# Expert routing: weight remainders on GpSimd, dots spread over the routing stretches, blocks and gate loads placed later

### Which function is being tuned?

```python
def peer_ffn(xn, wq, keys, u_tab, v_tab):       # D 1024, 8 heads, 128 x 128 experts, top 16
    q = (xb @ wq).reshape(C, 8, 2, 64)
    s = einsum('chpd,hpnd->chpn', q, keys)
    sv, si = top_k(s, 16)                        # per head and half
    cand = sv[:, :, 0, :, None] + sv[:, :, 1, None, :]
    cidx = si[:, :, 0, :, None] * 128 + si[:, :, 1, None, :]
    top_s, sel = top_k(cand.reshape(C, 8, 256), 16)
    eidx = take_along_axis(cidx.reshape(C, 8, 256), sel)
    g = softmax(top_s)
    act = gelu(einsum('chkd,cd->chk', u_tab[eidx], xb))
    return einsum('chk,chkd->cd', g * act, v_tab[eidx])
```

### What was edited?

For the 15 u tiles that go with each routing, GpSimd makes the remainder instead of VectorE, by a new function `split_one`, which waits for the tile before. In the last three routings GpSimd issues a gather after each remainder (in the first of them four at once after the third), and VectorE takes a dot at each of the 15 points where it made remainders. Beside the blocks VectorE still makes the remainders, but takes a dot only at every second block (`PACE`); behind the blocks it takes one dot per tile, not two. 80 instead of 76 dots come before the v tiles (`EARLY`), so 11 of them behind the blocks where there were 28. Each one-hot block is one u tile later on TensorE. The first gate load is issued two tiles earlier, and the second one among the v tiles, not together with the first.

```diff
+    def split_one(self, eng, n):
+        c, x = self.tiles[n].shape[1], n % self.SLOTS
+        eng.wait_ge(self.split, n)
+        eng.wait_ge(self.rounded, n + 1)
+        eng.tensor_tensor(self.lo[:, x, 0:c], self.buf[:, x, 0:c], self.hi[:, x, 0:c].bitcast(F32),
+                          ALU.subtract).then_inc(self.split, 1)
+        self.n_split = max(self.n_split, n + 1)
+        self.splitter = eng
...
-EARLY = 76
+EARLY = 80
+PACE = 2
+HEAD = 2
...
-                block_tile[START[r] + TURN + 1 + i] = b
+                block_tile[START[r] + TURN + 2 + i] = b
...
-                    if c == NK - 6:
+                    if c == NK - 8:
                         for i in range(2):
                             sp.wait_ge(g_stored[i], 16 * len(range(i, n_slices, 2)))
-                        for q in range(2):
-                            load_gates(q)
+                        load_gates(0)
+                    if c == NK - 6:
                         for n in range(AS):
...
                 for n in range(AS, NK):
                     load_act(n)
+                    if n == AS + 1:
+                        load_gates(1)
...
-                pool.wait_ge(spread, n_spread)
-                for s in range(2 * STEPS):
+                fetched_to = 0
+                for r in range(ST):
+                    for n in range(Q_WEIGHTS):
+                        lin.ring.split_one(pool, U0 + START[r] + n + 2)
+                        if r == 1 and n == HEAD:
+                            pool.wait_ge(spread, n_spread)
+                            for s in range(ROWS):
+                                fetch(s, t["peer_u"])
+                            fetched_to = ROWS
+                        if r and (r > 1 or n > HEAD):
+                            fetch(fetched_to, t["peer_u"])
+                            fetched_to += 1
+                    if r:
+                        more = sum(b % PACE == 0 for b in of_route[r])
+                        for s in range(fetched_to, fetched_to + more):
+                            fetch(s, t["peer_u"])
+                        fetched_to += more
+                for s in range(fetched_to, 2 * STEPS):
                     fetch(s, t["peer_u"] if s < STEPS else t["peer_v"])
...
-                    lin.ring.split_to(dve, U0 + min(ahead[0] + 2, NK))
+                    lin.ring.split_one(dve, U0 + ahead[0] + 1)
...
+                def beside(r):
+
+                    if r:
+                        early()
+
...
-                            weights()
+                            beside(r)
...
+                    ahead[0] += Q_WEIGHTS
                     for b in of_route[r]:
                         weights()
                         hots(b)
-                        if r:
+                        if r and b % PACE == 0:
                             early()
...
                 while ahead[0] < NK - 2:
                     weights()
-                    for _ in range(2):
-                        early()
+                    early()
```

More of the change, by code:

```diff
@@ L295, in split_to, with split_one @@
         self.feed.split_to(eng, self.first + m)
+    def split_one(self, eng, n):
+        self.feed.split_one(eng, self.first + n)
     def take(self, pe, n):
@@ L1868, in _ @@
                     weights()
-                    for _ in range(2):
-                        early()
+                    early()
                 assert dotted_to[0] == EARLY
+                if EARLY == STEPS:
+                    own.wait()
+                    dve.nop().then_inc(dotted, 1)
                 for n in range(NK):
```

### Where does the old version spend its time?

How to read it: one execution, slowest core, us unless ns; L and a number is a source line. 1 busy time by engine, 2 the same in 40 slices (tenths; PEclk the granted TensorE clock), 3 DMA queues, 4 the chain that set the end, 5 groups by cost and what they waited for, 6 DMA issues and landing times. The chain is left out here.

```text
span 3054.9 us, 39382 instructions
## 1 busy us (share of the span) xinstructions
PE 2918.0 (96%) x15042; PEld 2591.1 (85%) x15042; DVE 1802.1 (59%) x3227; ACT 996.8 (33%) x1582; POOL 999.0 (33%) x611
## 2 busy tenths in 40 slices
PE   8887999999999799999999999999999899999998
PEld 7554799999999799999998787888788898778886
DVE  6785777888887677887884843331143455333311
ACT  4345233443434222222223223222223456332212
POOL 3201500111112432433332544444432344454442
PEclk9767999999999899999999999999999789999999
DMA  3101256786959988999983232233331000223332
GB/s 130 34 1 42 95 145 206 225 277 200 296 179 308 385 294 304 329 324 329 331 305 113 90 104 83 97 97 102 98 130 31 4 1 15 76 83 97 97 103 70
DMA packets 195745, 475.83 MB, mean 156 GB/s; under 512 B 17205, under 2 KB 104117, under 8 KB 193253
## 3 DMA queue, kind: packets, MB, share of 16 engines
q1 hardware_dynamic: 167764, 370.54, 37.0%
q0 software_dynamic: 27648, 100.68, 9.5%
q10 hardware_dynamic: 144, 2.10, 0.2%
HBM read 415.47 MB, written 56.62 MB: 155 GB/s over the span
## 5 line engine op out<-in xcount | busy, mean ns | idle before, releaser
L262 ACT ACTIVATE w_hi<-w 128x1024 fp32r<-128x1024 f32 (+2 forms) x485 | 506.6, 1046 | 1236.3 <-DVE ffn_gates L2119 324.4
L272 POOL TENSOR_TENSOR w_lo<-w,w_hi 128x1024 fp32r<-128x1024 f32 (+2 forms) x229 | 542.4, 2379 | 693.6 <-ACT w_hi L262 693.6
L272 DVE TENSOR_TENSOR w_lo<-w,w_hi 128x1024 fp32r<-128x1024 f32 x256 | 313.5, 1225 | 190.7 <-ACT w_hi L262 158.5
L307 PE MATMUL peer_psum<-xn_hi,w_hi 128*128 128x416 f32 x1024 | 369.0, 360 | 16.2 <-ACT peer_act_out L1627 16.2
L308 PE MATMUL peer_psum<-xn_lo,w_hi 128*128 128x416 f32 x1024 | 363.2, 355 | 0.0
L309 PE MATMUL peer_psum<-xn_hi,w_lo 128*128 128x416 f32 x1024 | 362.7, 354 | 0.0
L307 PE MATMUL peer_psum<-peer_w_hi,w_hi 128*128 128x416 f32 x1024 | 359.8, 351 | 2.1 <-DVE peer_w_lo L404 1.4
L308 PE MATMUL peer_psum<-peer_w_lo,w_hi 128*128 128x416 f32 x1024 | 358.9, 350 | 0.0
L309 PE MATMUL peer_psum<-peer_w_hi,w_lo 128*128 128x416 f32 x1024 | 358.9, 350 | 0.0
L1463 POOL DMA_INDIRECT peer_gathered<-in_peer_u,peer_chosen_here x96 | 141.5, 1474 | 623.0 <-DVEq L1710 496.0
L307 PE MATMUL ffn_psum<-ffn_hn_hi,w_hi 128*128 128x512 f32 x704 | 275.8, 392 | 10.4 <-DVE ffn_hn_lo L617 6.6
(11 more groups left out here) (417 smaller groups left out, 5724.5 us busy)
## 6 DMA issues: line engine op xcount, KB each, us to landing
w<-in_peer_uT SPq DMA_DIRECT2D x128, 512.0 KB
w<-in_peer_v SPq DMA_DIRECT2D x128, 512.0 KB
w<-in_f_w_gu SPq DMA_DIRECT2D x88, 512.0 KB
peer_act<-peer_act_out SPq DMA_DIRECT2D x128, 208.0 KB
peer_gate<-peer_gates_out SPq DMA_DIRECT2D x26, 1024.0 KB, 8.1
peer_gates<-peer_gate SPq DMA_DIRECT2D x16, 1664.0 KB, 9.6
peer_act_in<-peer_act SPq DMA_DIRECT2D x128, 208.0 KB
w<-in_f_w_down SPq DMA_DIRECT2D x32, 512.0 KB
```

The costliest lines, as they stand in the source:

```text
L262: act.activation(self.hi[:, x, 0:c], self.buf[:, x, 0:c], ACT.Copy).then_inc(self.rounded, 1)
L272: eng.tensor_tensor(self.lo[:, x, 0:c], self.buf[:, x, 0:c], self.hi[:, x, 0:c].bitcast(F32), ALU.subtract).then_inc(self.split, 1)
L307: pe.matmul(out, w[0], x[0], start=start, stop=False)
```

### How long did it take before?

| what | before |
|---|---|
| median of 3 runs | 3062.26 us (3052.07 to 3065.22) |
| profiled execution | 3056.66 us, span 3054.9 us |
| TensorE matmul busy | 2918.0 us, 96% of the span |
| VectorE busy | 1802.1 us, 59% |
| ScalarE busy | 996.8 us, 33% |
| GpSimd busy | 999.0 us, 33% |
| u tiles on TensorE | from 380.5 to 1067.4 us |
| v tiles on TensorE | from 1068.4 to 1651.9 us |

### What was predicted before the run?

The prediction took TensorE to bound the kernel where the change acts. From 3062 us it took 18 us for the passage between the expert products and 6 us for the block waits, giving 3038 us, range 3019 to 3056 us.

### Faster or slower?

Change in run time: +0.71%.

The changed kernel takes 3078.48 us (3074.97 to 3083.96, 5 runs) against 3056.76 us of the kernel before in the same comparison: ratio 1.0071, 95% interval 1.0046 to 1.0096. The profiled execution has a span of 3073.2 us. From the first pass of the first u tile to the first pass of the first v tile it takes 1090.9 - 380.2 = 710.7 us, where the kernel before took 1068.4 - 380.5 = 687.9 us; these 22.8 us are more than the whole loss, since the two profiled spans differ by 18.3 us (3073.2 - 3054.9).

What follows compares the result with a forecast made beforehand.

Steps and rivals of the forecast that it cites:

- The crowded passage to the v tiles loses 22 us, and 18 of them come back.: From first to second expert product: fewer gathers and one gate load moved behind return about 18 of 22.4 us.
- The wait for the first one-hot block, 5.8 us, goes because the blocks come one tile later.: After each routing: TensorE's three waits, 5.8 us together, go because VectorE gets a whole further tile.
- Moving the remainders off VectorE pays for the dots.: Routing stretches: moving 60 remainders of 1.225 us off VectorE saves nothing itself but pays for the dots coming in.
- GpSimd's remainder and gather, 3.85 us, fit into a tile of 4.5 us.: Routing tile on GpSimd: remainder 2.38 us plus gather issue 1.47 us fit, with 0.65 us to spare.
- GpSimd's remainders and gathers and VectorE's dots slow one another, and the time is 3070 us: Over 45 routing tiles: 0.7 us longer each, 32 us lost against 24 gained; slower by over 0.5% had 0.08.

### Why was the prediction wrong: GpSimd's remainders stopped VectorE?

The main cause of the loss: VectorE's dots, and other arithmetic of the routing, stand still while GpSimd makes a remainder. Each of the 21 dots that started inside a GpSimd remainder ended 1.07 to 1.10 us after the remainder did, and took up to 2.96 us for 1.22 us of work. The last two routings became 12 and 15 us longer, and TensorE waited for the results of the three routings with dots for 29.3 us in all, where it had not waited before the change. With the 60 remainders cut to 8 of 1024 columns the kernel took 3038.04 us against 3059.18 us before the change (ratio 0.9935); with them whole it took 3078.48 against 3056.76 us (ratio 1.0071). Two rivals fell away: with the gathers issued ahead of the remainders the kernel took 3078.74 us, and with the blocks placed one tile earlier again 3076.11 us.

The Trainium skill, page "SBUF — State Buffer", section "Who interferes with whom", states the rule: a VectorE instruction with two SBUF inputs contends with a GpSimd instruction that reads SBUF, not with one that only writes, and whichever starts second waits until the first is through. The traces agree: a remainder reads two tiles, and a dot reads two and was held; where GpSimd only wrote zeros for about as long (2.25 us, not 2.50), dots and tensor_tensor instructions kept their 1.22 and 11.3 us and the kernel took 3047.50 us, against 3060.30 us before the change (ratio 0.9960).

The table shows what the last two routings with dots consist of on VectorE (us, worked out from the timelines), and what followed. The last two columns are the changed kernel with the remainders cut to 8 columns, and with fills of zeros instead of them.

| | before | changed | remainders of 8 columns | fills instead |
|---|---|---|---|---|
| length of the routing | 69.2, 68.9 | 81.4, 83.9 | 71.7, 72.3 | 75.5, 75.5 |
| 15 remainders (before) or 15 dots | 18.4, 18.4 | 25.2, 24.3 | 18.4, 18.4 | 18.4, 18.4 |
| waits for rounded tiles (before) or rows | 8.9, 8.6 | 5.8, 9.1 | 7.7, 8.6 | 11.1, 10.7 |
| 14 tensor_tensor instructions of the routing | 11.3, 11.3 | 16.2, 16.2 | 11.4, 11.3 | 11.3, 11.3 |
| TensorE's waits for the routed gates, all | none | 29.3 | 6.9 | 12.4 |
| kernel's time, ratio to before | 1 | 1.0071 | 0.9935 | 0.9960 |

Point by point:

- *The crowded passage to the v tiles loses 22 us, and 18 of them come back.* Right. 4.9 us were still lost there, so 17.5 came back. With the dots put back where they were, and the later blocks and split gate loads kept, 18.7 us were lost there again, at a DMA share of up to 1.02: so most of the gain came with the dots and their gathers, little of it with the gate load.
- *The wait for the first one-hot block, 5.8 us, goes because the blocks come one tile later.* It went, but the reason given isn't shown: with the blocks one tile earlier again, and the rest of the change kept, the wait was still only 0.3 us. What removes it stays open.
- *Moving the remainders off VectorE pays for the dots.* This failed. The balance was drawn with undisturbed durations: 15 remainders (18.4 us) out, 15 dots of 1.22 us in. In the changed kernel the 15 dots took 24 to 25 us and the routing's tensor_tensor instructions some 5 us more than before (16.2 us, not 11.3); the waits for rounded tiles went, but waits for gathered rows of 5.8 and 9.1 us came in their place. In the last two routings TensorE asked for the result 71.1 and 73.6 us after VectorE had begun; VectorE needed 81.4 and 83.9 us.
- *GpSimd's remainder and gather, 3.85 us, fit into a tile of 4.5 us.* Right by itself, and the wrong question. GpSimd measured 2.50 and 1.32 us and idled; the limit was the time by which VectorE had to finish, which the prediction didn't sum up at all.
- *GpSimd's remainders and gathers and VectorE's dots slow one another, and the time is 3070 us* was named as the strongest way to the other side; everything slower by over 0.5% had a chance of 0.08. It is what happened, at 3078 us. It was given as 0.7 us more for each of 45 routing tiles; in fact the price came in three stops of TensorE at the end of the routings, 29.3 us, with 11.6 us more behind ScalarE, which itself waited for VectorE, in the first. Some 5 us are left: 3.0 of them are two further short waits for ScalarE, the rest wasn't told apart.

So the step that failed is the one that let the moved remainders pay for the dots at undisturbed durations: VectorE's stops beside GpSimd were put at nothing in the sum, and the last two routings grew by 12 and 15 us. That the forecast of 3038 us equals the 3038.04 us measured with remainders of 8 columns is in part luck. The forecast took 24 us off a time of 3062 us; that run gained 0.65%, some 20 us, against a kernel of 3059.18 us, with most of GpSimd's work left out and 6.9 us of waits for the routed gates still in it. With the fills, which hold GpSimd nearly as long as the remainders did, the gain was 0.40%, some 12 us.

In the first routing with dots both causes act. It waits 17.7 us for its first rows and held up TensorE for 20.3 us. With the remainders cut to 8 columns the wait for rows was still 17.2 us, and TensorE still stopped for 8.6 us; so 11.7 us went with the remainders. Whether the 8.6 us would go with earlier gathers stays open: no run fetched those rows earlier.

### What carries over to other kernels?

When work is moved from one engine to another, ask what the two will do to each other while they run side by side, above all VectorE and GpSimd with two-input instructions; look in the trace before for instructions of theirs that overlap, and whether one ends a fixed time after the other. Sum up the engine that has a deadline (here VectorE, until TensorE's transposes), with the durations that it will have beside its new neighbour, not only the engine that receives the work. And where a change has parts that gain and parts that lose, the parts can be told apart by runs: here spreading the dots freed the passage (17.5 us), and the GpSimd remainders beside them cost more (29.3 + 11.6 us of new waits).

### What did the runs show of the hardware?

- GpSimd's remainder (two tiles read, 128x1024, 2.40 us) and VectorE's dot hold each other up nearly whole, in both directions: a dot of 1.22 us took up to 2.96 us and ended at least 1.07 us after the remainder; a remainder that started inside a dot took up to 3.36 us and ended 2.25 to 2.27 us after the dot.
- Not only instructions that read two tiles were held. A cast of VectorE that reads one (128x256, uint32 to f16) and started inside a remainder took 2.36 us in the changed kernel; the three that met none took 0.75 to 0.76 us. In the trace:

```profile
408.89 2.36 DVE L1786 CAST peer_sif<-peer_si 128x256 f16<-128x256 uint32 x1
```

- VectorE's searches didn't notice GpSimd. In the group view from 376 to 1068 us they take the same time beside whole remainders (first line, the changed kernel) and beside remainders of 8 columns (second):

```profile
L1768 DVE FIND_INDEX8 peer_si<-peer_sv,peer_scores 128x8 uint32<-128x128 f32 x64 | 18.4, 287 | 0.0
```

```profile
L1768 DVE FIND_INDEX8 peer_si<-peer_sv,peer_scores 128x8 uint32<-128x128 f32 x64 | 18.2, 285 | 0.0
```

- Neither fills by GpSimd (0.96 us for 1024 columns) nor its issue of a gather held a dot up: the dot of 690.88 us above started inside the gather's issue of 690.27 us (0.95 us) and took 1.22 us, and so did all seven that started inside one (1.22 to 1.23 us). Fills held up something smaller: the six tensor_scalar instructions of a routing, 1.0 us elsewhere, took 1.6 and 1.8 us in the last two routings of the run with fills, where some of them met a fill.
